# An encoder block on eight cores: how the gates' first inputs and third weight are brought into SBUF during attention

**Profiler page.** The page is one execution under the profiler, slowest core; times in us unless marked ns, Lnnn a source line. Parts: engine busy times, 40 slices in busy tenths (PEclk is TensorE's granted clock), DMA queues, the critical chain, the costliest instruction groups (busy, mean ns, idle before and its releaser), DMA issues.

```text
span 1855.2 us, 30488 instructions; the slowest of 8 cores (1840.8 to 1855.2 us)
## 1 busy us (share of the span) xinstructions
PE 1783.1 (96%) x9992; PEld 895.1 (48%) x9992; DVE 830.4 (45%) x1431; ACT 673.7 (36%) x1252; POOL 380.2 (20%) x412
## 2 busy tenths in 40 slices
PE   6999898899999989999999999999999999999998
PEld 3666554455555544444444444444444444444443
DVE  5887687646666535656622222222223222232212
ACT  4754699777777651010012121211212122121111
POOL 2001344345455513333400000000000000000000
PEclk9999999899999999999999999999999999999999
DMA  9635456865444488999696230302213121130101
GB/s 238 187 104 137 105 152 170 169 184 180 148 139 152 132 204 268 282 236 287 167 212 121 80 80 35 102 23 98 62 46 96 30 97 52 46 108 29 69 1 57
DMA packets 133575, 235.79 MB, mean 127 GB/s; under 512 B 60882, under 2 KB 92145, under 8 KB 126705
## 3 DMA queue, kind: packets, MB, share of 16 engines
q1 hardware_dynamic: 95665, 165.13, 29.3%
q0 software_dynamic: 24608, 28.87, 11.0%
q10 hardware_dynamic: 13152, 39.85, 5.7%
HBM read 174.59 MB, written 76.01 MB: 135 GB/s over the span
## 4 chain that ended last, share of the span: by engine, by line
PE 87%; DMA 4%; DVE 3%; issue 3%; ACT 2%; POOL 1%; DVEq 0%; ACTq 0%; SPq 0%; POOLq 0%
PE psum L775 16%; PE psum L758 16%; PE psum L763 16%; PE psum L582 11%; PE psum L707 6%; PE psum L693 6%; PE psum L435 2%; PE psum L475 2%; PE psum L407 2%; DMA arena<-arena 2%; PE psum L679 2%; PE psum L599 1%; PE psum L478 1%; PE psum L496 1%; PE psum L409 1%
## 5 line engine op out<-in xcount | busy, mean ns | idle before, releaser
L758 PE MATMUL psum<-arena 128*128 128x512 bf16 x1408 | 332.6, 379 | 1.7 <-DVE arena L1417 1.3
L763 PE MATMUL psum<-arena 128*128 128x512 bf16 x1408 | 332.6, 379 | 0.0
L1458 DVE TENSOR_TENSOR arena<-psum,arena 128x512 bf16<-128x512 f32 x176 | 121.6, 691 | 429.6 <-PE psum L763 418.2
L775 PE MATMUL psum<-arena 128*128 128x512 bf16 x1408 | 305.2, 379 | 0.0
L1017 ACT ACTIVATE arena<-psum 128x512 f32<-128x512 f32 x176 | 104.7, 596 | 438.3 <-PE psum L758 435.7
L582 PE MATMUL psum<-arena 128*128 128x512 bf16 x1024 | 231.9, 379 | 9.8 <-ACT arena L925 9.6
L758 PEld LDWEIGHTS psum<-arena 128*128 128x128 bf16 x1408 | 137.6, 98 | 168.3 <-issue 2.6
L775 PEld LDWEIGHTS psum<-arena 128*128 128x128 bf16 x1408 | 137.8, 98 | 166.1
L763 PEld LDWEIGHTS psum<-arena 128*128 128x128 bf16 x1408 | 137.7, 98 | 166.2
L1572 POOL TENSOR_SCALAR arena<-arena 128x1 f32<-128x1 f32 x64 | 12.2, 190 | 851.1 <-ACT arena L1025 517.4
L582 PEld LDWEIGHTS psum<-arena 128*128 128x128 bf16 x1024 | 99.1, 98 | 118.9 <-issue 12.3
(11 more groups left out here) (145 smaller groups left out, 2191.1 us busy)
## 6 DMA issues: line engine op xcount, KB each, us to landing
arena<-x SPq DMA_DIRECT2D x64, 512.0 KB, 7.0
arena<-x2s SPq DMA_DIRECT2D x64, 512.0 KB, 4.4
tabs<-arena SPq DMA_DIRECT2D x16, 1024.0 KB, 4.5
arena<-tabs SPq DMA_DIRECT2D x32, 512.0 KB, 4.8
sgs<-arena ACTq DMA_DIRECT2D x16, 1024.0 KB, 6.3
arena<-sgs SPq DMA_DIRECT2D x16, 1024.0 KB, 11.5
x2s<-arena ACTq DMA_DIRECT2D x32, 512.0 KB, 8.3
y<-arena SPq DMA_DIRECT2D x32, 512.0 KB, 2.6
```

Source lines behind the costliest of these rows:

```text
L758: ins = PE.matmul(bank(mo % 2), lhsT=wfg[mo // 4][:, k, ms], rhs=hh[:, k, :], start=k == 0, stop=k == 7)
L763: ins = PE.matmul(bank(2 + mo % 2), lhsT=wfu[mo // 4][:, k, ms], rhs=hh[:, k, :], start=k == 0, stop=k == 7)
L775: ins = PE.matmul(bank(4 + half), lhsT=aT[:, mo, sub * 128:(sub + 1) * 128], rhs=wfd[mo // 4][:, mo % 4, half * 512:(half + 1) * 512], sta ...
L1458: DV.tensor_tensor(out=aT[:, mo, :], in0=bank(2 + mo % 2), in1=sgf[mo % 2], op=ALU.mult).then_inc(aT_done, 1)
```

**Timings so far.**

- Time, median of 3 runs: 2134.79 us (1993.73, 2134.79, 2185.48)
- The profiled execution's own time: 1856.25 us
- Its span, slowest core (5): 1855.2 us, mean granted clock 0.993
- Its span, fastest core (1): 1840.8 us, mean granted clock 0.997
- Medians of the two dies: 1850.2 and 1852.9 us
- TensorE matmul busy, core 5: 1783.1 us (96%)
- VectorE, ScalarE, GpSimd busy: 830.4, 673.7, 380.2 us
- ScalarE busy from 220 to 240, 240 to 260 and 260 to 280 us: 20.00 of 20 us in each
- Mean busy share of the DMA engines in these: 0.50, 0.49, 0.56
- Issues: third gate weight; activations: 317.0 us; 305.3 and 306.0 us
- One issue of a weight piece by GpSimd: whole; an eighth (first stage): 919 ns; 572 ns

**Computes.**

```python
h = rmsnorm(x, norm1_g)
q, k, v, u, g_attn, g_ssm = jnp.split(h @ w_in, SPLITS, axis=-1)
attn = windowed_gqa(partial_rope(q), partial_rope(k), v, attn_sink)   # |i-j| <= 128, 8 heads, 2 kv heads
ssm = bidirectional_s5(u, ...)                                        # 32 groups of 16 channels, gelu, GLU
merged = (jax.nn.sigmoid(g_attn) * (attn @ w_attn_branch)
          + jax.nn.sigmoid(g_ssm) * (ssm @ w_ssm_branch))
x = x + merged @ w_out
h2 = rmsnorm(x, norm2_g)
x = x + (jax.nn.silu(h2 @ w_ffn_gate) * (h2 @ w_ffn_up)) @ w_ffn_down
return rmsnorm(x, norm_f_g)
```

**Modification.**

`hTg[0]` is loaded in four parts of two k-blocks each, at b = 5 to 8, and `hTg[1]` in four at b = 9 to 12, where both came in whole at b = 9. `wgc[2]` is loaded in eight parts of one k-block each: three at b = 13, three at b = 14, two at b = 15, where it came whole at b = 13. TensorE waits for the sums of the parts.

```diff
@@ pe_gate
             if q % 16 == 0 or q == 104:
-                PE.wait_ge(hg_in[n % 2], 16 * (n // 2 + 1))
+                PE.wait_ge(hg_in[n % 2], 48 + 16 * (n // 2 + 1))
             if q < 16 and q % 4 == 0:
-                PE.wait_ge(wg_in[q // 4], 16)
+                PE.wait_ge(wg_in[q // 4], 128 if q // 4 == 2 else 16)
@@ pool_program
             for b in range(16):
-                if b == 13:
+                if b >= 13:
                     PL.wait_ge(score_done, scores_through(47))
-                    load_w(win_d[:, 2304:2816], wgc[2], wg_in[2])
+                    for kc in ((0, 1, 2), (3, 4, 5), (6, 7))[b - 13]:
+                        PL.dma_start(out=wgc[2][:, kc], in_=win_d[kc * 128:(kc + 1) * 128, 2304:2816]).then_inc(wg_in[2], 16)
@@ sp_program
-            def load_h(n):
-                SP.dma_start(out=hTg[n], in_=hT_d[0][:, :, n * 512:(n + 1) * 512]).then_inc(hg_in[n], 16)
+            def load_h(n, part):
+                ks = slice(part * 2, part * 2 + 2)
+                SP.dma_start(out=hTg[n][:, ks], in_=hT_d[0][:, ks, n * 512:(n + 1) * 512]).then_inc(hg_in[n], 16)
@@ sp_program, in the loop over b
-                if b == 9:
+                if 5 <= b < 9:
+                    SP.wait_ge(score_done, scores_through(15))
+                    load_h(0, b - 5)
+                if 9 <= b < 13:
                     SP.wait_ge(score_done, scores_through(31))
-                    load_h(0)
-                    load_h(1)
+                    load_h(1, b - 9)
```

**Effect.** Run time stayed within half a per cent, down by 0.21%.

The changed kernel takes 1854.22 us (median of 10 runs), the kernel before 1858.62 us in the 10 runs beside it. The ratio is 0.9979, with a 95% interval of 0.9969 to 0.9989: about 4 us faster. With seven more runs its median is 1858.62 us, near its profiled execution (1856.25 us).

The account below looks back on a forecast made before the run. Attention was taken to run at ScalarE's pace until the transfers stall it, with TensorE setting the end afterwards. Removing most of the burst gains 12 us: 1856 to about 1844 us profiled, 2134.8 - 12 = 2123 us timed, range 1985 to 2180 us.

Parts of the forecast that it names:

- faster, within 2%: Whole kernel: 2123 us forecast against 2134.8 us; chance of staying within 2% 0.86, faster by over 2% 0.10, slower 0.04.
- The level of the time: Timed execution: base 2134.8 us less 12 us gives 2123 us; range set by earlier timed runs, 1993.73 to 2185.48 us.
- The stall in attention: Attention, 320 to 342 us: late transposes hold the output's four buffers; core 5 loses 12.6 us, most of the burst removed.
- half idle: Attention, b = 5 to 12: the activations' loads move to where the DMA engines were said to be half idle.
- Nothing later wins this back.: Behind attention: TensorE sets the end from there on, so the stall's 12 us count as gain on the slowest core.
- The other side: Third weight's last parts land late, delay the fourth; gates at q = 8 and 12 wait: 12.6 plus 5 us, 2140 us.

**Why the prediction was right and wrong.**

The way the time goes was right (faster, within 2%), and so was the stall that the change removes. The number was not: the measured 1854.22 us lies outside the stated range of 1985 to 2180 us, and of the 12 us forecast as gain, about 4 us came.

**The level of the time.** I took the median of the three timed runs, 2134.79 us, as the base and their spread as the range. That step failed. Over ten runs the kernel before has a median of 1858.62 us, and its profiled execution had taken 1856.25 us at a mean granted clock of 0.992 to 0.997 on all cores. The profiled execution was the evidence for the level, and I had put it into the sum (1856 to about 1844 us) and then left it out of the range.

**The stall in attention.** I said that the transposes that free the output's buffers come late behind the activations (issued at 305 us) and the third weight (317 us), and that this costs the slowest core 12.6 us between 320 and 342 us. That was right, and only a little large. On that core TensorE's wait for the output went from 11.0 to 0.8 us, its matmuls between 320 and 342 us from 108 to 220, and the slowest core reaches the first gate, the first matmuls behind attention, at 351.0 us instead of 362.0. With the third weight put back in one piece the wait is still at most 1.9 us and the ratio 0.9982; with the activations put back in one piece at most 4.8 us and 0.9992. The long stall needed both transfers whole, and splitting the activations alone gives as much as the whole change. That the activations' parts go where the DMA engines are half idle is true of the first five (issued from 269 to 305 us, DMA share 0.55 on core 5 before). The last three leave at 313 to 332 us, where the share was 1.08 before.

The Trainium skill's page "DMA: Bandwidth & Descriptors", section "Issuing engines are not separate DMA queues", says that DMAs issued from different engines run on the same 16 DMA engines and interleave. The trace agrees: on core 5 transposes issued by the sync engine landed in 10.5 us (median of six) beside GpSimd's weight and the sync engine's own activations, and in 3.5 us once these came in parts.

**"Nothing later wins this back."** This is the step that failed in the sum. I counted the 12 us of the stall as gain of the whole kernel, since TensorE sets the end from there on, and put what comes behind attention at nothing; the profiled execution gained 4.7 us and the timed ratio is 0.9979. Of the 11.0 us that the slowest core is ahead at the first gate, 4.4 us are lost before the scan's first output (6.6 us ahead), 1.8 us by the feed-forward part (4.8 us ahead). Most of the loss is one wait. Each step of the scan needs a table that attention computes, stores to HBM and loads again, and TensorE has no second table when it gets there. It waits for it on seven of eight cores, up to 5.2 us and 2.3 us in the mean of all eight, where before no core did. The second table is there 25.2 to 31.0 us behind the first gate, where it was 19.2 to 22.8 us before, and the scan starts 25.1 us behind it in both kernels. Core 2, which waits 5.2 us, needs 44.2 us from the first gate to the first output where it needed 36.3, 7.9 us more; its granted clock from 366 to 400 us is 0.90, where it was 1.00 before.

The second table's reload waits for the store of the last table, and both share the DMA engines with the fourth gate weight, issued 2.0 to 2.8 us ahead of the first gate. With that load left out the wait is gone on every core (36.3 or 36.4 us again from first gate to first output) and the ratio is 0.9964, though in that profile the first gate came 1.6 us later in the mean than with the change. With the first activations and the third weight left out the wait stays (39.2 us in the mean, against 39.3 with the change) and the ratio is 0.9962. With all of them left out it is 0.9942, 10.8 us: near the forecast gain, but only with all these loads gone. The 95% intervals of the first two ratios overlap that of the change (0.9969 to 0.9989); only that of the last (0.9925 to 0.9958) lies clear of it. So the main cause of the measured outcome: the change takes 7.4 us in the mean (11.0 between the slowest cores) off attention, and 3.0 us in the mean (4.4 between the slowest cores) are given back in the first steps of the scan, where the second table now comes too late. This part is shown by the load left out. The rest of the loss, 0.8 us in the mean (1.7 between the slowest cores) up to the last matmuls of the feed-forward part, is not explained.

**The other side.** I named the late last parts of the third weight and the fourth weight's wait as the strongest way to a slower kernel. No gate waited for the third or the fourth weight in the changed kernel; the fourth weight did harm, but to the tables. When it was put behind them, the gates waited 7.4 to 15.5 us for it and the ratio was 1.0040.

**What stays open.** Even where nothing of the early transfers is left, the last tables land later behind the first gate (16.9 to 19.5 us) than in the kernel before (14.5 to 17.6 us), with the same loads and stores of the core's own from there on. So why the table is late after the change and was not before is open. What differs is that the cores now come there together: their first gates lie within 5.5 us (4 us without the transfers), against 16.3 us before, when the stall hit each core by another amount. The Trainium skill's page "HBM Reference", section "Specifications (TRN2)", says that the two cores of a domain share its bandwidth; with that, cores that arrive together would lengthen each other's transfers. No run here sets one core apart from its neighbour, so this is argued and not shown, and the traces speak both ways. Without the early loads cores 4 and 5, 3.9 us apart at the first gate, are the only ones that don't wait (second table at 25.1 and 22.3 us), while the others, within 1.1 us of their neighbours, have it at 27.6 to 28.7 us. But with the activations put back whole the same two cores, 4.1 us apart, have it at 29.5 and 26.8 us. The feed-forward part also takes a little longer in the mean: 913.1 us from its first matmul to the start of its last before, 913.9 after, 914.3 with the fourth weight put later, and 915.3 to 916.3 us in the other five kernels. This was not pursued.

**What to carry to other kernels.**

A large load in the middle of a stage that lives on short DMA round trips is best spread over many steps; look at the time to landing of the short ones beside it. Before counting a removed stall in full, ask what the engine will find when it arrives earlier, and how much slack the next transfers have: here a store and a reload were over 2.3 us before the scan's first step on the tightest core, and when they took longer, over a third of the gain at that point went there. And where three timed runs stand 137 to 329 us above the profiled execution, their median is no safe level: ten runs came to 1858.62 us, the profiled one to 1856.25 us.

**What the runs showed of the hardware.**

The fourth weight (1024 KB as it lands) took 11.9 to 15.8 us to land on the eight cores of the kernel before, and 17.5 to 19.9 us with the change. When it was issued 9.6 to 12.5 us behind the first gate instead of 2.0 to 2.8 us ahead of it, beside the tables' reloads and the next weight, it took 18.3 to 24.9 us (on core 1 24.5, and 15.4 before). So the time to landing of one and the same transfer differed by a factor of up to two with when it was issued. Without it in flight, the last table's store took 6.4 to 7.9 us in place of 11.8 to 13.8 us.

A stall also cost clock. The windows of the kernel before, core 5 (start and end, length, busy time of TensorE, of its weight load, VectorE, ScalarE and GpSimd, granted clock, DMA share, GB/s):

```profile
320.00:325.00 5.00, 0.00 (x0) 0.00 (x0) 0.42 (x1) 0.78 (x2) 0.00 (x0) 0.74 1.03 205
325.00:330.00 5.00, 4.25 (x37) 2.67 (x38) 4.58 (x14) 2.32 (x6) 2.11 (x2) 0.58 1.41 42
330.00:340.00 10.00, 5.84 (x61) 3.13 (x57) 2.52 (x8) 6.61 (x15) 2.12 (x2) 0.97 1.16 211
340.00:350.00 10.00, 8.94 (x79) 5.57 (x80) 8.82 (x22) 6.72 (x14) 4.23 (x4) 0.69 0.48 135
```

TensorE ran nothing for 5 us from 320 us on; in the 5 us after that the granted clock was 0.58, so mostly at the lower level, 1.2 GHz. Behind the second gap, 5.1 us that end at 341.1 us, it was 0.69 from 340 to 350 us. A single 128x512 matmul of attention's scores (L475) took 0.63 us at 327.0 and at 342.3 us, and 0.38 us at 330.1 us. So the stalled core needed longer for the work that followed, on top of its idle time.
